# Dot products that read their second operand from PSUM, with a shorter PSUM ring for VectorE

**Profiler page.** How to read it: one execution, slowest core, us unless ns; L and a number is a source line. 1 busy time by engine, 2 the same in 40 slices (tenths; PEclk the granted TensorE clock), 3 DMA queues, 4 the chain that set the end, 5 groups by cost and what they waited for, 6 DMA issues and landing times.

```text
span 1920.1 us, 20831 instructions
## 1 busy us (share of the span) xinstructions
PE 1503.0 (78%) x7541; PEld 709.3 (37%) x7541; DVE 1086.8 (57%) x2812; ACT 456.2 (24%) x1105; POOL 826.7 (43%) x776
## 2 busy tenths in 40 slices
PE   8989897888989677878989897769788855556554
PEld 8544565346633223433456332224333311111111
DVE  3422287147665553944667664755934788744444
ACT  1211423012112343331222114342321222211111
POOL 0000000015332576754454323774734577776674
PEclk9998878998999878879999998788889976675666
DMA  9975454869999899999999997999899999999996
GB/s 310 321 226 166 144 163 134 273 219 402 398 397 357 314 350 366 365 334 396 384 391 400 398 367 283 343 350 325 302 328 379 354 342 370 354 383 364 357 360 251
DMA packets 248789, 625.16 MB, mean 326 GB/s; under 512 B 17748, under 2 KB 55828, under 8 KB 248504
## 3 DMA queue, kind: packets, MB, share of 16 engines
q0 software_dynamic: 110736, 402.88, 56.2%
q1 hardware_dynamic: 137952, 220.96, 32.9%
HBM read 611.55 MB, written 12.23 MB: 325 GB/s over the span
## 4 chain that ended last, share of the span: by engine, by line
PE 48%; DVE 13%; DMA 11%; POOL 10%; issue 9%; ACT 5%; another core or an unknown queue 3%; SPq 0%; DVEq 0%; ACTq 0%; POOLq 0%
PE bank L617 24%; POOL BIG L537 10%; PE bank L574 10%; DMA wbuf<-in_w_in_dram 8%; PE bank L680 6%; ACT BIG L1027 4%; DVE BIG L1353 3%; PE bank L657 3%; DMA BIG<-in_peer_v_dram,BIG 2%; DMA BIG<-in_peer_u_dram,BIG 2%; ACT L1027 1%; DVE BIG L1623 1%; DVE BIG L1595 1%; PE bank L905 1%
## 5 line engine op out<-in xcount | busy, mean ns | idle before, releaser
L574 PE MATMUL bank<-BIG 64*64 64x512 f32 x3072 | 517.6, 782 | 247.7 <-DMA BIG<-in_peer_v_dram,BIG 113.2
L537 POOL DMA_INDIRECT BIG<-in_peer_u_dram,BIG x384 | 416.0, 1083 | 551.2 <-DVEq L1748 427.5
L537 POOL DMA_INDIRECT BIG<-in_peer_v_dram,BIG x384 | 407.8, 1062 | 520.9 <-PE bank L574 401.5
L617 PE MATMUL bank<-wbuf,BIG 128*128 128x512 f32 x1152 | 534.7, 620 | 30.9 <-DMA wbuf<-in_w_in_dram 25.5
L1353 DVE CUSTOM_DVE_ANT_0 BIG<-BIG 128x1024 f32<-128x1024 f32 x384 | 459.8, 1223 | 143.8 <-DMA BIG<-in_peer_u_dram,BIG 138.5
L617 PEld LDWEIGHTS bank<-wbuf,BIG 128*128 128x128 f32 x1152 | 222.8, 198 | 335.1 <-issue 317.8
L574 PEld LDWEIGHTS bank<-BIG 64*64 64x64 f32 x3072 | 124.3, 162 | 587.3 <-issue 417.0
L1027 ACT ACTIVATE BIG<-bank 128x512 f32<-128x512 f32 (+5 forms) x231 | 118.2, 539 | 680.8 <-PE bank L617 334.9
L1027 ACT ACTIVATE BIG<-cst,small 128x64 f32<-128x64 f32 x384 | 111.9, 339 | 316.6 <-DVE small L1348 222.9
L657 PE MATMUL bank<-cst,BIG 128*128 128x128 f32 (+3 forms) x531 | 93.6, 330 | 68.7 <-DVE BIG L1323 19.6
L680 PE MATMUL bank<-BIG,wbuf 128*128 128x128 f32 x1152 | 137.8, 283 | 9.2 <-DMA wbuf<-in_w_in_dram 7.1
(11 more groups left out here) (161 smaller groups left out, 962.5 us busy)
## 6 DMA issues: line engine op xcount, KB each, us to landing
wbuf<-in_w_in_dram SPq DMA_DIRECT2D x108, 1024.0 KB
wbuf<-in_w_ssm_br_dram SPq DMA_DIRECT2D x24, 1024.0 KB
wbuf<-in_peer_wq_dram SPq DMA_DIRECT2D x24, 1024.0 KB
wbuf<-in_w_attn_br_dram SPq DMA_DIRECT2D x12, 1024.0 KB
wbuf<-in_w_out_dram SPq DMA_DIRECT2D x12, 1024.0 KB
BIG<-in_state_ssm_dram SPq DMA_DIRECT2D x16, 512.0 KB, 6.9
out_s_ssm_dram<-BIG SPq DMA_DIRECT2D x16, 512.0 KB, 3.8
BIG<-in_peer_u_dram,BIG POOLq DMA_INDIRECT x384
```

Of the source, the lines that this page charges most:

```text
L537: pool.indirect_dma_start(slot, None, table, bass.IndirectOffsetOnAxis(ap=eidx[:, col:col + 1], axis=0)).then_inc(done, 16)
L574: last = mm(acc[i][64 * half:64 * half + 64, :], dg[rows, :], vslot[k][rows, 512 * half:512 * half + 512], start=False, stop=False, skip_g ...
L617: last = mm(dst[:, :], lhs[:, HALF * h + k, :], w[:, k, :], start=(first and h + k == 0), stop=(end and h == 1 and k == HALF - 1))
```

**Old kernel.**

| | before |
|---|---|
| median of 3 runs | 1920.03 us (1912.47 to 1929.06) |
| profiled execution | 1922.1 us, span 1920.1 us |
| TensorE busy | 1503.0 us, 78% |
| VectorE busy | 1086.8 us, 57% |
| GpSimd busy | 826.7 us, 43% |
| DMA | 625.16 MB, mean 326 GB/s |
| chain that ended last | TensorE 48%, VectorE 13%, DMA 11%, GpSimd 10%, issue 9% |

**Task.**

```python
x_prompt (1, 256, 1024); x_sample (8, 16, 1024); peer_u, peer_v (16384, 1024)   # all float32

h = layer_norm(ALPHA * x + mix, ln1_g, ln1_b)
...                                   # per token: 128 experts and their softmax gates, from h
ug = u[expert]
vg = v[expert]
act = gelu(einsum('td,thkd->thk', h, ug))
out = einsum('thk,thkd->td', gate * act, vg)
y = layer_norm(ALPHA * h + out, ln2_g, ln2_b)
```

**Patch.** The eight PSUM banks become one tensor, of which banks 4 and 5 are called `hcopy`. At the first tick of each tile VectorE copies the tile's `H` there in two halves, and all dot products of the tile take `hcopy` in place of `H`. VectorE's ring shrinks from banks 0 to 3 to banks 0 and 1, and ScalarE's ring moves from banks 4 and 5 to 2 and 3.

```diff
-VR, SR = 4, 2
+VR, SR = 2, 2
...
-        psum = [ctx.enter_context(nc.psum_tensor(f"bank{i}", [P, 512], F32)) for i in range(8)]
+        banks = ctx.enter_context(nc.psum_tensor("bank", [P, 8 * 512], F32))
+        psum = [banks[:, i * 512:(i + 1) * 512] for i in range(8)]
         acc = psum[6:8]
+        hcopy = banks[:, 4 * 512:6 * 512]
...
             def sbank():
                 sd.take(pe)
-                return psum[VR + sf.n % SR]
+                return psum[2 + sf.n % SR]
...
             def bank():
                 k = sf.n % SR
                 sf.take(act)
-                return psum[VR + k]
+                return psum[2 + k]
...
+                if k < TOTAL and k % BLOCKS == 0:
+                    own(cp(hcopy[:, 0:512], H[k // BLOCKS][:, 0:512]))
+                    own(cp(hcopy[:, 512:D], H[k // BLOCKS][:, 512:D]))
+                    own.settle()
                 if k < TOTAL:
                     for j in range(WB):
                         s = k % RING * WB + j
                         dve.wait_ge(u_in[s], 16 * (k // RING + 1))
-                        nc.vector.tensor_tensor_reduce(uslot[s], uslot[s], H[k // BLOCKS], 1.0, 0.0, ALU.mult,
+                        nc.vector.tensor_tensor_reduce(uslot[s], uslot[s], hcopy, 1.0, 0.0, ALU.mult,
                                                        ALU.add, dots[k % 2][:, j:j + 1]).then_inc(dot_done, 1)
```

**Predicted.** It took about 63% of the last stretch's chain of waits to run at GpSimd's cadence, with DMA's share already 0.95. 1920 - 13 - 8 + 12 = 1911, rounded to 1910 us; 8 times in 10 between 1880 and 1938.

**Outcome.** Run time went up by 4.2%.

The changed kernel takes 2007.85 us (median of 10 runs, 1994.2 to 2013.34) against 1926.88 us for the kernel before, measured beside it: ratio 1.0423, 95% interval 1.0391 to 1.0456. It is 81 us slower.

The account below looks back on a forecast made before the run.

Parts of the forecast that it names:

- The price of the ring: VectorE's ring of two banks lets TensorE run only two results ahead; estimated cost 12 us in all.
- The streams' price: In the streams' tile, TensorE's state updates wait for drained banks, 18.7 us even with four; 4 us more estimated.
- The prompt tiles: In the scan's groups the third decay bank waits for VectorE's multiplication; 1 us in each of 8 prompt groups.
- The gather: Gathers lengthened by dots' second SBUF operand, about 102 us extra over 768; a PSUM operand removes this.
- 13 us in the last tile: Gain from faster gathers, 1560 to 1910 us: 18 us possible, 13 credited because DMA's share was already 0.95.
- The 8 us credited earlier: Gain from faster gathers before 1560 us, only 8 us because GpSimd mostly waits for TensorE to use rows.
- The other side: Expert ticks behind blocked decay banks starve GpSimd; ring costs 40 us, giving 1940 us; slower by over 1%: 0.22.

**Why the prediction was wrong.**

The forecast was 1910 us (1880 to 1938), most likely a small gain; the kernel took 2007.85 us against 1926.88. The main cause is the ring of PSUM banks that VectorE drains, cut from four to two: with that cut alone and the dot products reading SBUF as before, the kernel took 1993.18 us against 1928.22, which is 65 of the 81 us. With the ring of four given back only while the streams' tile is computed, the changed kernel took 1955.03 us, 53 us less.

**The price of the ring: the step that failed.** I gave 12 us to it: 4 for the streams' scan and 1 for each of 8 groups of the prompt tiles' scans. Alone it cost 65 us. Measured by the lag between equal VectorE instructions, the change lost 48.0 us in the streams' scan and 15.4 and 16.4 us in the two others. The streams' price came from TensorE's waits for drained banks (18.7 us with four banks, a sum that counts overlapping waits twice: 5.2 us before matmuls and 13.5 us before weight loads). That is the wrong side as well: with four banks these waits left VectorE waiting only 6.1 us. What counts is VectorE waiting for results, 6.1 us before and 55 us after: 39.2 us for the chunks of states and 15.8 us (9.8 + 6.0) for the products that follow them. It could have been worked out: a chunk of states has four results, and TensorE must transpose the next chunk in between. With four banks it leaves the four results and transposes while VectorE works on them; with two it waits for the drain first.

**A second term that was missing: TensorE's clock.** In the streams' scan the mean granted clock fell from 0.82 to 0.60, and TensorE's busy time for about the same matmuls rose from 77.9 to 107.5 us. With the ring of four given back there, both returned (0.82, 77.5 us), so it was the short ring that brought the clock down. Single chunks of states show how much each weighs. With the clock at or near 2.4 GHz a chunk came every 2.5 us with four banks and every 3.9 us with two; at 1.2 GHz, every 3.4 and 5.5 us. Of the way from 2.5 to 5.5 us about 1.4 us is the ring and 1.6 us the clock, by an estimate that rests on a single chunk for the 3.9 us (granted clock 0.88). The kernel before ran at 1.2 GHz for part of the scan too, so the 48 us as a whole were not split. The Trainium skill, "TensorE: Matmul & The Clock Gate", section "A second HAM failure mode: psum-queue depth-cycling", tells of a kernel whose clock swings because cycling through PSUM banks leaves short idle times between groups of matmuls; this case's trace agrees, with a granted clock that changes between 0.50 and 1.00 in the scan and a mean of 0.60 against 0.82.

**The prompt tiles.** I expected TensorE to block on the third of the banks with decay results that each group of the scan needs, and to hold up its expert tick with it. The blocking is there: with a ring of three the two prompt scans lost only 4.5 and 1.0 us, against 12.5 and 9.4 with two, dots from SBUF in both. The held tick is the smaller part: with the tick put ahead of the decay banks the scans still lost 13.9 and 12.9 us, and in the first of them VectorE's wait moved from the products (11.3 us, beside 4.0 us on the decay banks) to the decay banks (11.2 us).

**The gather: right in mechanism, empty in value.** That a second operand in SBUF lengthens gathers was right: means went from 1083 and 1062 ns to 950 and 958, and a gather under a running dot took 0.93 us. With the ring of two and the dots reading SBUF again, the means were 1072 and 1060 ns, so it is the operand and not the ring. Sorted by overlap in the traces, the gathers that met a dot took 1160 ns on average before and 949 ns after, the others 965 and 959 ns. The Trainium skill, "SBUF — State Buffer", section "Who interferes with whom", says that a VectorE instruction with two SBUF inputs gets in the way of a GpSimd instruction that reads SBUF, and that one with at most one SBUF input doesn't, outside the two-port modes; the traces agree, since the gathers fell to 950 and 958 ns only where the operand's place changed, and 91 us of GpSimd time went.

But I credited 13 us in the last tile because 63% of its chain of waits ran at GpSimd's cadence, with DMA as the ceiling. The stretch went from 319.0 to 317.2 us. A shorter step in a loop of waits is only worth what no other leg of the loop takes back: GpSimd's busy time fell by 25.1 us there and its waits rose by 23.5. DMA's bytes were not the ceiling either: with half rows of `v` the stretch took 324.9 us with dots from SBUF and 317.6 with dots from PSUM. Which leg holds it (the landing of rows, a limit by rows and not by bytes, the two ticks between a `u` row and the use of `v`, the three slots of a ring) stays open. The 8 us credited earlier did not come either; between the places named the lag only swings, by up to 7 us.

**The rest.** The dots from PSUM cost 14.7 us beyond the short ring (2007.85 against 1993.18 us, medians measured at different times). Not all of it need be theirs: of the 18.6 us between the last lags of the two traces (86.1 and 67.5 us), 8.6 us were there before the streams' scan, where no dot has run. Six copies of some 0.69 us account for at most about 4. The two prompt scans lost 31.8 us in place of 21.9. Another 5.6 to 7.8 us are lost when the first expert sums are closed, in all four kernels with dots from PSUM that were run and in none of the others. The causes of the last two are not settled, and other stretches give some of it back.

**The other side.** The way to a slower time that I named, 40 us for the ring and 1940 us, was right in kind. It put the loss on expert ticks and starved gathers; 48.0 of the 81 us were made before the first gather.

**What to carry to other kernels.**

When a ring of PSUM banks is to be cut, count how many results the producer leaves in one go before it turns to other work (here four per chunk of states, three per group of decays): in this kernel a ring below that count put the producer's other work in line with the consumer's, in every repetition, and TensorE's clock fell as well. Price it by the consumer's waits with the shorter ring, at both levels of the clock, not by the producer's waits before. Credit a faster step inside a loop of waits with nothing until the loop's other legs are shown to be shorter.

**What the runs showed of the hardware.**

- The median gather issued by GpSimd takes 937 or 938 ns with either kind of dot; it is the tail of long ones that goes when the dot's second operand lies in PSUM (means 1083 and 1062 to 950 and 958 ns, the longest of `u` from 3422 to 2605 ns). The dot itself took 1223 and 1216 ns.
- A quarter fewer gathered bytes left the stretch of 220 gathers as long as it was (317.6 us against 317.2), although DMA's share had been 0.97 there: a share near 1 did not mean that bytes were the limit.
- In the streams' scan 131 us at a mean granted clock of 0.60 held the TensorE work that took 86 us at 0.82, so the stretch with more waits also had longer matmuls: the group of the scan's L918 products took 1026 ns on average, against 596 ns before.
